# Earlier log forget gates in an mLSTM stage, and layer-norm edges by column halves

## The edit

In the mLSTM stage the combination of the log forget gates is done one step of the loop earlier, ahead of that step's split. At five of the six layer-norm edges the two long vector operations are done by column halves with a signal for each half, the first half of the first tile is turned by TensorE ahead of the last product of the stage before, and VectorE's sums, statistics and low parts come in another order.

```diff
@@ last_rows
-    def last_rows(pe, chunks, turn):
+    def last_rows(pe, chunks, turn, turn_next=None):
...
                 for r in range(2):
+                    if b == 3 and q == len(chunks) - 1 and r == 1 and turn_next is not None:
+                        turn_first(pe, turn_next)
@@ open_stage
         if not edge["early"]:
-            turn_tile(pe, edge, 0)
+            turn_tile(pe, edge, 0, 1 if edge.get("begun") else 0)
@@ turn_tile
-    def turn_tile(pe, edge, t):
+    def turn_tile(pe, edge, t, first=0):
...
-        for half in range(2):
+        for half in range(first, 2):
             if "half_ready" in edge:
                 edge["half_ready"](pe, t, half)
             turn_bank(pe, edge["src"], t, half, edge["scaled"])
+
+    def turn_first(pe, q):
+        pe.wait_ge(ln_half.sem, ln_half.count(q, 0))
+        turn_bank(pe, x, 0, 0)
@@ norm_vector, normed(t)
-            else:
+            elif pre is not None:
                 turned_vector(dve, xpass, 0, 1)
-            ch.link(nc.vector.scalar_tensor_tensor(out=Z[:, t, :], in0=Z[:, t, :], scalar=mv[:, t, 0:1], in1=gb[:, 0, :],
-                                                   op0=ALU.subtract, op1=ALU.mult))
+            halves = (slice(0, 512), slice(512, D)) if pre is None else (slice(0, D),)
+            for c in halves:
+                ch.mark(nc.vector.scalar_tensor_tensor(out=Z[:, t, c], in0=Z[:, t, c], scalar=mv[:, t, 0:1], in1=gb[:, 0, c],
+                                                       op0=ALU.subtract, op1=ALU.mult))
+            ch.wait()
             dve.wait_ge(ln_rstd.sem, ln_rstd.count(q, t))
-            nc.vector.scalar_tensor_tensor(out=x[:, t, :], in0=Z[:, t, :], scalar=rstd[:, t:t + 1], in1=gb[:, 1, :],
-                                           op0=ALU.mult, op1=ALU.add).then_inc(ln_done.sem, 1)
+            for c in halves:
+                nc.vector.scalar_tensor_tensor(out=x[:, t, c], in0=Z[:, t, c], scalar=rstd[:, t:t + 1], in1=gb[:, 1, c],
+                                               op0=ALU.mult, op1=ALU.add).then_inc((ln_done if c.stop == D else ln_half).sem, 1)
@@ norm_vector
+        if pre is None:
+            for a in range(2):
+                summed_up(0, a)
+                spread(0, a)
+            normed(0)
+            summed_up(1, 0)
+            turned_vector(dve, xpass, 0, 0)
+            spread(1, 0)
+            summed_up(1, 1)
+            turned_vector(dve, xpass, 0, 1)
+            spread(1, 1)
+            normed(1)
+            for half in range(2):
+                turned_vector(dve, xpass, 1, half)
+            dve_steps[0] = ch.n
+            for k in (3, 4):
+                split_low(dve, n_last + k)
+            return
@@ mlstm_vector
-            if u == 4:
+            if u == 3:
                 dve.wait_ge(ml_ln.sem, 1)
                 dve.wait_ge(ml_cap.sem, 1)
                 nc.vector.scalar_tensor_tensor(out=lnf[:], in0=raw_g[:, :, 8:16], scalar=0.0, in1=absf[:], op0=ALU.min,
@@ norm_edge
-        return dict(xpass=xpass, src=x, scaled=False, early=False, ready=lambda pe, t: pe.wait_ge(ln_done.sem, ln_done.count(q, t)))
+        return dict(xpass=xpass, src=x, scaled=False, early=False, begun=True,
+                    half_ready=lambda pe, t, half: pe.wait_ge((ln_half, ln_done)[half].sem, (ln_half, ln_done)[half].count(q, t)))
```

More of the change, by code:

```diff
@@ L309, in two_block_model @@
     ln_done = signal("ln_done", TT)
+    ln_half = signal("ln_half_done", TT)
     turned = signal("turned_by_pe", 2 * TT)
@@ L603, in hidden_rows, with hidden_last_rows @@
         rows_product(pe, n, h_hi[:, s % 3, :], h_lo[:, s % 3, :], first=s == 0)
-    def hidden_last_rows(pe, order, n0, hid0, turn):
+    def hidden_last_rows(pe, order, n0, hid0, turn, turn_next=None):
         last_rows(pe, [(n0 + order.index(("rows", s)), h_hi[:, s % 3, :], h_lo[:, s % 3, :],
-                        lambda s=s: pe.wait_ge(hid_lo, hid0 + s + 1)) for _, s in order[-2:]], turn)
+                        lambda s=s: pe.wait_ge(hid_lo, hid0 + s + 1)) for _, s in order[-2:]], turn, turn_next)
     def ffn_bank(kind, s):
@@ L623, in ffn_tensor @@
                              between=(lambda: turn_hidden(pe, hid0, 0, 4)) if (kind, s) == ("gate", 1) else None)
-        hidden_last_rows(pe, FFN_ORDER, n0, hid0, 3 * l + 2 * j)
+        hidden_last_rows(pe, FFN_ORDER, n0, hid0, 3 * l + 2 * j, 3 * l + 2 * j if (l, j) != (DEPTH - 1, 1) else None)
     def ffn_scalar(act, l, j):
@@ L1147, in mix_tensor @@
         last_rows(pe, [(n1 + 2, pair(aT_hi, 3), pair(aT_lo, 3), lambda: pe.wait_ge(mixT_lo.sem, mixT_lo.count(l, 2))),
-                       (n1 + 3, pair(aT_hi, 1), pair(aT_lo, 1), lambda: pe.wait_ge(mixT_lo.sem, mixT_lo.count(l, 3)))], 3 * l + 1)
+                       (n1 + 3, pair(aT_hi, 1), pair(aT_lo, 1), lambda: pe.wait_ge(mixT_lo.sem, mixT_lo.count(l, 3)))], 3 * l + 1, 3 * l + 1)
     def probs(e):
@@ L3035, in opening_edge @@
     def opening_edge():
-        return dict(xpass=0, src=x, scaled=False, early=False, ready=lambda pe, t: pe.wait_ge(x_landed[t], 16))
+        return dict(begun=False, xpass=0, src=x, scaled=False, early=False, ready=lambda pe, t: pe.wait_ge(x_landed[t], 16))
     def norm_edge(q, xpass):
-        return dict(xpass=xpass, src=x, scaled=False, early=False, ready=lambda pe, t: pe.wait_ge(ln_done.sem, ln_done.count(q, t)))
+        return dict(xpass=xpass, src=x, scaled=False, early=False, begun=True,
+                    half_ready=lambda pe, t, half: pe.wait_ge((ln_half, ln_done)[half].sem, (ln_half, ln_done)[half].count(q, t)))
     def prenorm_edge(q, xpass):
```

## The computation

```python
def layer_norm(x, g, b):
    mu = jnp.mean(xf, axis=-1, keepdims=True)
    var = jnp.mean(jnp.square(xf - mu), axis=-1, keepdims=True)
    y = (xf - mu) * lax.rsqrt(var + LN_EPS)
    return (y * g + b)

for l in range(2):                                   # first block
    x = layer_norm(ALPHA * x + 0.5 * swiglu(x, ...), ln_g[l, 0], ln_b[l, 0])
    x = layer_norm(ALPHA * x + token_mix(x, ...), ln_g[l, 1], ln_b[l, 1])
    x = layer_norm(ALPHA * x + 0.5 * swiglu(x, ...), ln_g[l, 2], ln_b[l, 2])

# second block, mLSTM layer: gates of 8 heads, one number per token and head
f_pre = soft_cap(proj[..., -8:] + gate_b[1])         # 15 * tanh(. / 15)
lf = jax.nn.log_sigmoid(f_pre)                       # min(f, 0) - log(1 + exp(-|f|))
bcum = jnp.cumsum(lf, axis=-1)                       # over the tokens
```

## The kernel as it stood

| | |
|---|---|
| median of 3 runs | 2469.0 us (2468.1 to 2474.7) |
| profiled execution | 2470.6 us, its span 2468.8 us |
| TensorE busy | 2403.3 us, 97% |
| VectorE busy | 1501.5 us, 61% |
| ScalarE busy | 1068.1 us, 43% |
| TensorE waiting for `aT_lo` (L732) at its first product | 14.4 us in 13 places |
| TensorE waiting for the log forget gates (L2075) | 2.9 us in one place |

### Its profile

One profiled execution on the slowest core, in us unless ns is written; L12 is line 12 of the kernel. 1 busy time (PEld: TensorE's weight loads), 2 busy tenths in 40 slices (PEclk: granted clock), 3 DMA queues, 4 the chain that ended last, 5 costly groups with the idle time before them and its releaser, 6 DMA issues. The chain is left out here.

```text
span 2468.8 us, 42893 instructions
## 1 busy us (share of the span) xinstructions
PE 2403.3 (97%) x18882; PEld 2222.7 (90%) x18882; DVE 1501.5 (61%) x2042; ACT 1068.1 (43%) x1319; POOL 151.8 (6%) x177
## 2 busy tenths in 40 slices
PE   8999999999999999999999999999998999999998
PEld 8999889999999799899889989899997998998997
DVE  5457664465567645667565556755676556866554
ACT  4334643333336543363343345533465335533432
POOL 0100000020000100001110000100001000111000
PEclk9999999999999999999999999999999999999999
DMA  6756355575564455543155554555545555423553
GB/s 228 241 188 155 107 175 184 186 226 190 185 165 128 151 187 186 158 139 104 53 196 188 188 156 137 171 188 188 178 137 171 188 188 162 121 87 103 181 188 118
DMA packets 320809, 405.37 MB, mean 164 GB/s; under 512 B 48688, under 2 KB 281232, under 8 KB 320624
## 3 DMA queue, kind: packets, MB, share of 16 engines
q1 hardware_dynamic: 314960, 383.50, 49.1%
q0 software_dynamic: 5664, 19.13, 2.5%
HBM read 401.55 MB, written 1.05 MB: 163 GB/s over the span
## 5 line engine op out<-in xcount | busy, mean ns | idle before, releaser
L402 DVE TENSOR_TENSOR w_lo<-raw,w_hi 128x2048 fp32r<-128x2048 f32 (+2 forms) x363 | 813.6, 2266 | 123.7 <-ACT w_hi L395 123.4
L395 ACT CAST w_hi<-raw 128x2048 fp32r<-128x2048 f32 (+2 forms) x363 | 685.5, 1890 | 462.5 <-PE ps L410 403.8
L408 PE MATMUL ps<-aT_hi,w_hi 128*128 128x256 f32 x2840 | 810.3, 285 | 0.0
L409 PE MATMUL ps<-aT_lo,w_hi 128*128 128x256 f32 x2840 | 804.4, 283 | 0.0
L410 PE MATMUL ps<-aT_hi,w_lo 128*128 128x256 f32 x2840 | 804.3, 283 | 0.0
L408 PEld LDWEIGHTS ps<-aT_hi,w_hi 128*128 128x128 f32 x2840 | 543.3, 191 | 7.0 <-issue 1.9
L409 PEld LDWEIGHTS ps<-aT_lo,w_hi 128*128 128x128 f32 x2840 | 543.5, 191 | 4.2 <-issue 0.5
L410 PEld LDWEIGHTS ps<-aT_hi,w_lo 128*128 128x128 f32 x2840 | 543.3, 191 | 0.5
L408 PE MATMUL ps<-w_hi,h_hi 128*128 128x512 f32 x928 | 363.6, 392 | 5.8 <-DVE h_lo L1758 4.6
L409 PE MATMUL ps<-w_lo,h_hi 128*128 128x512 f32 x928 | 362.6, 391 | 0.0
L410 PE MATMUL ps<-w_hi,h_lo 128*128 128x512 f32 x928 | 361.4, 389 | 0.0
(11 more groups left out here) (370 smaller groups left out, 1944.6 us busy)
## 6 DMA issues: line engine op xcount, KB each, us to landing
raw<-in_mlp_w SPq DMA_DIRECT2D x128, 1024.0 KB, 5.4
raw<-in_ffn_wd SPq DMA_DIRECT2D x44, 1024.0 KB, 4.9
raw<-in_ffn_wg SPq DMA_DIRECT2D x43, 1024.0 KB, 5.3
raw<-in_ffn_wu SPq DMA_DIRECT2D x43, 1024.0 KB, 5.3
raw<-in_gdn_w_in SPq DMA_DIRECT2D x32, 1024.0 KB, 5.7
raw<-in_mlstm_w_in SPq DMA_DIRECT2D x12, 1024.0 KB, 5.4
raw<-in_diff_w_in SPq DMA_DIRECT2D x12, 1024.0 KB, 5.3
raw<-in_w_in SPq DMA_DIRECT2D x8, 1024.0 KB, 5.2
```

The costliest lines, as they stand in the source:

```text
L395: nc.scalar.copy(used_part(hi_slot(n), n), used_part(raw[:, n % RAW, :], n)).then_inc(hi_ready, 1)
L402: nc.vector.tensor_tensor(used_part(lo_slot(n), n), used_part(raw[:, n % RAW, :], n), used_part(hi_slot(n), n).bitcast(F32), ALU.subtract) ...
L408: nc.tensor.matmul(dst, l_hi, r_hi, start=start, stop=False)
L409: nc.tensor.matmul(dst, l_hi, r_lo, start=False, stop=False)
```

## Measured

Run time stayed within half a per cent, down by 0.21%.

Over 20 runs of each kernel on the chip the changed kernel took 2465.58 us (median; 2458.04 to 2467.76) and the kernel before 2469.77 us (2465.28 to 2475.17). The ratio is 0.9979, with a 95% interval of 0.9971 to 0.9986: 3.5 to 7.2 us faster, and within 0.3%. (The two medians alone give 0.9983, which lies inside the interval.) The profiled execution has a span of 2463.6 us, 5.2 us less than before.

The account below looks back on a forecast made before the run. TensorE, busy for 97% of the span, was taken to bound the kernel. The gates' 5.7 us and the edges' 2.0 us sum to 7.7 us, giving 2461.2 us, between 2458.0 and 2465.0.

Parts of the forecast that it names:

- That only TensorE's idle time and slow stretches can be won: Whole kernel: TensorE is busy for 97% of the span, so only its idle time and slow stretches can be won.
- The main cause, the gates: mLSTM stage: combining log forget gates ahead of the split lets running sums follow the projection at once; 5.7 us in all.
- the split itself would not be late: mLSTM stage: the weight chunk's split isn't delayed by the earlier combination, since its high part lands only at about 1469.8.
- the low clock hangs on the wait: mLSTM stage, behind the idle stretch: clock 0.50; without the wait, 26 matmuls at 0.12 instead of 0.21 us save 2.4 us.
- The sums' term: mLSTM stage: 0.3 us gained for TensorE's running sums themselves, beside 3.0 us of waiting and 2.4 us for 26 matmuls.
- The edges: the step that failed: Five layer-norm edges: first product about 1.1 us earlier, partly lost waiting at the second tile; about 0.4 us each stay, 2.0 together.
- The feared loss: Edges and mLSTM stage: reordered VectorE chain and held-back product delay second tile 1.5 us an edge, clock still falls; near 2473 us.

## Looking back

### Why the prediction was partly right

The forecast was 2461.2 us, 7.7 us less, of which 5.7 us were to come from the mLSTM stage and 2.0 us from the edges (2469.0 less 7.7 is 2461.3; the 0.1 us is a slip). The measured gain is 0.21%, 3.5 to 7.2 us, so its direction was right and its sum too large. Nearly all of the gain comes from the earlier log forget gates, 6.1 us in their stage; the edges gave nothing. From 2469.0 us the measured ratio gives 2463.8 us, inside the forecast range of 2458.0 to 2465.0; the median of the 20 runs, 2465.58 us, lies 0.6 us above that range.

- **That only TensorE's idle time and slow stretches can be won** was right. The changed kernel has the same TensorE work, and the edges, which moved VectorE's work about but left TensorE's arrival behind the second tile where it was, changed nothing.
- **The main cause, the gates.** That the log forget gates, combined ahead of the split, would end TensorE's wait was right: with that one line changed the kernel took 2463.61 us against 2469.09 us, a ratio of 0.9981, and with all of the change but that line 2469.12 us, a ratio of 1.0002. The stretch from the scaled gates to the first head fell from 19.06 to 12.92 us, 6.1 us where 5.7 were forecast. That the split itself would not be late was right too: its high part was ready at 1470.39 us, 1.6 us after the combination was done.
- **That the low clock hangs on the wait** was right. With 24 extra matmuls in the place of the wait, and the gates combined as late as before, the granted clock stayed at 1.00 and the stretch took 16.02 us: 3.0 us of the 6.1 are the lower of TensorE's two levels, 1.2 instead of 2.4 GHz, and 3.1 us the wait. The forecast had 3.0 for the wait and 2.7 for the clock, 2.4 for the 26 matmuls (26 times 0.09 is 2.3; spacings of 0.213 and 0.120 us give the 2.4) and 0.3 for the sums. The sums' term was too small: they took 1.24 us at the low clock and 0.59 in the changed kernel, so 0.65 us. The matmuls of 256 columns start 0.21 us apart at the low level and 0.12 us apart at the high one, so the clock costs each of them 0.09 us. The Trainium skill, "TensorE: Matmul & The Clock Gate", section "Wait — 56ns, not 53.3ns?", has matmuls start N / 1.2 GHz apart at the low level and N / 2.4 GHz plus 2.5 ns apart at the high one, by estimate 213 and 109 ns for 256 columns. The trace's 0.21 us agrees with the first; its 0.12 us is longer than the second, and the measurement decides.
- **The edges: the step that failed.** The forecast said that TensorE would lose part of the earlier first product at the second tile, as VectorE's chain to that tile does not get shorter, and counted on 0.4 us that stay at each edge, 2.0 us in all. It had the first half right: the first product came 1.1 us sooner, and the second tile took it back. But the chain did not keep its length either: it grew from 6.79 to 7.60 us between the ends of the two norms at the first edge. So 0.1 us stayed at two edges and 0.1 us was lost at two others; the remaining one had a late chunk. Of the growth, 0.59 us are a wait that the new order makes: VectorE comes to the low part of the first turned piece before ScalarE has made its high part. With the second tile's statistics put into that wait, one swap, every edge fell to 10.2 us from 10.8, and the chain to 7.05 us; the kernel's ratio to the one before was 0.9964, but two of its 4 runs had a mean granted clock of 0.996 and 0.997, so a part of that is the clock. The rest of the growth, 7.05 against 6.79 us, is the halves: a pair takes 1.40 or 1.41 us where one whole operation took 1.28, and the chain has two pairs, 0.25 us. The Trainium skill, "VectorE: DVE Perf Modes", section "The TRN2 errata — SBUF-src ops pay a fixed extra latency per instruction", says that each instruction with its source in SBUF pays a fixed cost again, so that many small tiles cost more than one large one. The trace's 0.12 to 0.13 us a pair has that sign.
- **The feared loss**, a second tile delayed by 1.5 us an edge and a clock that falls all the same, did not come: at the first edge the second norm ended at 208.63 instead of 208.19 us, and since TensorE turned its first half ahead of that end, the next product started at 209.09 us, no later than the 209.31 of before.
- **The chances.** 0.53 was given to faster by over 0.3% and 0.44 to within 0.3%. So the larger chance stood on the side that did not come. Without the 2.0 us of the edges the sum would have been 5.7 us, 0.23%, on the side that came.

### What to carry to other kernels

A result that another engine is waiting for should be computed as soon as its inputs are there, ahead of a long operation that nobody waits for yet; on TensorE a 2.9 us wait was worth about twice its length, since the clock behind it fell. Where two tiles follow each other through one vector chain, what counts is when the second one is ready: an earlier first product only moves TensorE's wait to the second tile, unless that tile, or its first half, is ready sooner too. When operations are reordered to serve a neighbour early, look for the new wait in the chain itself, and put a piece of independent work into it.

### What the runs showed of the hardware

Waits of the same length do not always lower the clock. TensorE waits 1.9 us at about 303 us in the kernel before and in the changed one, and the mean granted clock from 300 to 312 us was 0.72 in the one and 1.00 in the other; in the profiles of all six kernels measured here it was 0.72 four times and 1.00 twice. The waits of about 1.37 us at the kernel before's five edges showed 1.00, and the 2.9 us wait for the gates was followed by 0.50 in both profiles that have it. The low stretch behind the gates cost 3.0 us, so a profiled span can differ by a few us by such stretches alone.

At the first edge GpSimd's power operation on one column took 1.54 us beside VectorE's 1.27 us whole operation on two SBUF tensors, 1.01 and 0.99 us beside the halves of 0.7 us, and 0.56 us when VectorE was reading PSUM (L732, the low part of a turned piece, in the kernel before). In the first three it ended about 0.45 us behind the VectorE instruction that was running when it started. That it waits for that instruction was only read from the traces, and not tested.
